# One more slab per scan group of layer one is split into high and low parts

## What was changed

The slab of the fourth step (number 3) of each of layer one's eight scan groups is no longer whole. ScalarE and VectorE split it in the group's first step (three slabs ahead), and TensorE multiplies it in 24 matmuls of parts. Slab 6 stays whole.

```diff
-        WHOLE = (3, 6)
+        WHOLE = (6,)
 
         def whole(s):
 
             return S_GROUP <= s < S_GB and (s - S_GROUP) % 8 in WHOLE
```

## What the kernel has to compute

```python
u = _rms_norm(x, mix_norm[i])
proj = u @ w_in[i]
p_glu, p_z, p_xbc, p_dt, p_gate = jnp.split(proj, splits, axis=-1)
y_a = _conformer_branch(p_glu, ...)   # gate, 31-tap depthwise convolution, norm, matmul
y_b = _ssd_branch(p_z, p_xbc, p_dt, ...)   # 5-tap convolution, chunked scan in 8 groups, norm, matmul
g_a, g_b = jnp.split(jax.nn.sigmoid(p_gate + gate_bias[i]), 2, axis=-1)
x = x + (g_a * y_a + g_b * y_b) @ w_o[i]
```

## Baseline

| | before |
|---|---|
| median of 3 runs, us | 1339.09 (1329.61 to 1340.72) |
| profiled execution, us | 1327.1 |
| its span on the slowest core, us | 1325.4 |
| TensorE busy | 1261.4 us, 95% |
| VectorE busy | 924.0 us, 70% |
| ScalarE busy | 689.8 us, 52% |
| chain that ended last | PE 51%, DVE 9%, DMA 4%, ACT 3% |

### Profiler output for the unedited kernel

How to read it: one execution, slowest core, us unless ns; L and a number is a source line. 1 busy time by engine, 2 the same in 40 slices (tenths; PEclk the granted TensorE clock), 3 DMA queues, 4 the chain that set the end, 5 groups by cost and what they waited for, 6 DMA issues and landing times.

```text
span 1325.4 us, 24038 instructions; the slowest of 8 cores (1319.0 to 1325.4 us)
## 1 busy us (share of the span) xinstructions
PE 1261.4 (95%) x9344; PEld 1096.6 (83%) x9344; DVE 924.0 (70%) x1854; ACT 689.8 (52%) x1195; POOL 55.9 (4%) x108
## 2 busy tenths in 40 slices
PE   6999999799999999999999999999998999999986
PEld 5999998799888889999999999999994367774421
DVE  5656578799999999766756568656677388882110
ACT  6534357567776776556534347434353236765211
POOL 2011500200000000000000000000000010000000
PEclk9999999799999999999999999999998999999998
DMA  8788754434443346555666646665559999568997
GB/s 271 203 259 239 220 165 154 142 140 147 169 150 139 128 159 207 175 158 151 201 181 185 193 144 218 188 183 184 181 154 300 331 313 329 189 189 274 323 325 260
DMA packets 78081, 272.35 MB, mean 205 GB/s; under 512 B 10128, under 2 KB 11488, under 8 KB 77968
## 3 DMA queue, kind: packets, MB, share of 16 engines
q1 hardware_dynamic: 72752, 257.46, 61.1%
q0 software_dynamic: 5072, 13.35, 3.1%
q10 hardware_dynamic: 144, 0.00, 0.0%
HBM read 263.89 MB, written 6.88 MB: 204 GB/s over the span
## 4 chain that ended last, share of the span: by engine, by line
PE 51%; DVE 9%; DMA 4%; ACT 3%; issue 2%; DVEq 0%; ACTq 0%
PE bank L1869 33%; PE bank L2141 8%; PE bank L2055 6%; DMA wtail<-in_slabs 3%; DVE wlo L1324 2%; DVE cacc L1527 2%; DVE bc L1553 1%; DMA late_slots<-in_slabs 1%; ACT whi L820 1%; PE bank L2147 1%; PE bank L2179 1%; DVE M L1574 1%; PE bank L2010 1%; ACT L811 0%; DVE acc L1335 0%
## 5 line engine op out<-in xcount | busy, mean ns | idle before, releaser
L1324 DVE TENSOR_TENSOR wlo<-wraw,whi 128x1024 fp32r<-128x1024 f32 x297 | 362.4, 1220 | 51.0 <-ACT whi L820 50.9
L1869 PE MATMUL bank<-uhi,whi 128*128 128x256 f32 x1280 | 372.3, 291 | 15.8 <-DVE ulo L1389 10.1
L820 ACT ACTIVATE whi<-wraw 128x1024 fp32r<-128x1024 f32 x297 | 312.0, 1051 | 107.4 <-PE bank L1869 107.3
L1869 PE MATMUL bank<-ulo,whi 128*128 128x256 f32 x1280 | 364.8, 285 | 0.0
L1869 PE MATMUL bank<-uhi,wlo 128*128 128x256 f32 x1280 | 364.7, 285 | 0.0
L1869 PE MATMUL bank<-hhi,whi 128*128 128x256 f32 x1008 | 286.9, 285 | 3.5 <-DVE hlo L1418 1.8
L1869 PE MATMUL bank<-hlo,whi 128*128 128x256 f32 x1008 | 285.2, 283 | 0.0
L1869 PE MATMUL bank<-hhi,wlo 128*128 128x256 f32 x1008 | 285.2, 283 | 0.0
L1869 PEld LDWEIGHTS bank<-uhi,whi 128*128 128x128 f32 x1280 | 248.1, 194 | 21.6 <-DVE ulo L1389 10.1
L1869 PEld LDWEIGHTS bank<-ulo,whi 128*128 128x128 f32 x1280 | 248.3, 194 | 1.1
L1869 PEld LDWEIGHTS bank<-uhi,wlo 128*128 128x128 f32 x1280 | 248.2, 194 | 0.0
(11 more groups left out here) (342 smaller groups left out, 1416.1 us busy)
## 6 DMA issues: line engine op xcount, KB each, us to landing
wraw<-in_slabs SPq DMA_DIRECT2D x292, 512.0 KB, 4.4
wtail<-in_slabs SPq DMA_DIRECT2D x120, 512.0 KB, 9.8
late_slots<-in_slabs SPq DMA_DIRECT2D x30, 512.0 KB, 14.9
far_slots<-in_slabs SPq DMA_DIRECT2D x21, 512.0 KB, 10.8
wraw<-in_slabs SPq DMA_DIRECT2D x24, 384.0 KB, 3.2
all_image<-cv POOLq DMA_DIRECT2D x7, 512.0 KB, 5.6
front_slot<-in_slabs SPq DMA_DIRECT2D x7, 512.0 KB, 7.8
seg<-all_image POOLq DMA_DIRECT2D x8, 384.0 KB, 3.5
```

The costliest lines, as they stand in the source:

```text
L820: a_.activation(whi[:, t % RING, :], wraw[:, t % RAWS, :], ACT.Copy).then_inc(hi_ready, 1)
L1324: v_.tensor_tensor(wlo[:, t % RING, :], wraw[:, t % RAWS, :], f32(whi[:, t % RING, :]), ALU.subtract).then_inc(lo_ready, 1)
L1869: ins = t_.matmul(out[:, 0:w.stop - w.start], a[:, slot, cols], b[:, at + k, w], start=start and k == 0 and a is whi and b is hi, stop=sto ...
```

## A guess before measuring

The prediction took VectorE to set the length of layer one's scan groups, with TensorE less than 1 us per group behind. Eight groups 0.9 us longer, some 7 us, net 5 to 8 on 1339, gave 1346 us, between 1335 and 1354.

## On the chip

New time over old: 1.0077, so slower.

| | before | after |
|---|---|---|
| median of 20 runs, us | 1328.97 | 1342.81 |
| lowest run, us | 1326.97 | 1333.55 |
| ratio | | 1.0077, 95% interval 1.0042 to 1.0112 |
| cores that kept their clock, mean span, us | 1322.6 (8 cores, profiled execution) | 1331.3 (136 core spans, 20 runs) |

The account below looks back on a forecast made before the run.

Parts of the forecast that it names:

- VectorE limits, TensorE's saving is idle time: Layer one's scan groups: VectorE sets the length; TensorE's 0.59 us less per group, 4.7 over eight, mostly becomes idle time.
- The price of the subtraction: Layer one's scan groups: VectorE's added 1.22 us, less about 0.3 us of fillable idle time, lengthens each group by 0.9 us.
- The sum: Layer one's eight scan groups: 0.9 us longer each, some 7 us in all; net 5 to 8 us on 1339 us.
- The last group's lag may be caught up: After the scan groups VectorE falls to 29.81 of 40 us, so a lag of a microsecond or two may be caught up.
- The starting point: Whole kernel: the time before the change was taken as 1339 us.
- The strongest way to no loss: Slabs split three ahead carry VectorE's lag, worked off only after 520 us; TensorE's 4.7 us come out, giving 1335 us.

## Review

### Why the prediction was right in its direction and mechanism, and where it was off

The prediction was a loss of 0.5%, 1346 us in a range of 1335 to 1354. Measured were 1342.8 against 1329.0 us, 0.8% slower (interval 0.4 to 1.1%).

**The main cause.** In layer one's scan groups VectorE is full: 39.7 of every 40 us, before and after. The change hands it one 1.22 us subtraction (the making of a low part) more per group, and a group grows from 31.05 to 32.19 us at full clock. With the subtraction alone taken out of the changed kernel, the group is 31.05 us again. With the slab of the seventh step split in place of the fourth's, so that the subtraction stands behind the decay product M that TensorE waits for, it is 32.18 us: the sum counts, not the place. Each group's M matmuls mark its place in time. Six of the eight added subtractions fall between the first M and the seventh; six times 1.14 us are 6.8 us of the 8.3 us by which undisturbed cores became slower.

**VectorE limits, TensorE's saving is idle time: right.** The 0.59 us that three matmuls of parts save against a whole-float slab were forecast to be mostly waited away. With the subtraction out, the group is 31.05 us long as in the kernel before, and TensorE's wait for M was 0.57 us longer.

**The price of the subtraction: this step failed in its size.** The forecast took off about 0.3 us of VectorE's idle time per group that the 1.22 us could fill, and came to 0.9 us. A group grew by 1.14 us, and no idle time was filled: in a group's distance of the kernel before VectorE is busy 30.80 of 31.05 us, with the change 31.94 of 32.19, idle 0.25 us in both. The missing 0.08 us are overlap. VectorE starts its next instruction 1.13 us after a subtraction's start; two neighbours in the changed kernel, core 6:

```profile
464.39 1.22 DVE L1324 TENSOR_TENSOR wlo<-wraw,whi 128x1024 fp32r<-128x1024 f32 x1
465.52 0.69 DVE L1584 TENSOR_TENSOR yz<-bank,yz 128x512 f32<-128x512 f32 x1
```

The sum still came near, 7 us forecast and 6.8 measured, by luck: it counted eight groups at 0.9 us where six paid 1.14. The other two subtractions stand ahead of the first M, which starts no earlier (272.0 us, below) when they are left out.

**"The last group's lag may be caught up": not shown.** From the eighth M to the end the mean of the undisturbed cores fell by 1.2 us, but the cores of one execution lie 6 us apart there, and on core 6 it rose by 2.0.

**What the sum did not have.** The first M matmuls start 2.7 us later (means of undisturbed cores, 269.4 and 272.1 us; core 6 by itself starts no later). TensorE waits ahead of them for a DMA of the scan's operands (`seg`), 8.7 instead of 6.8 us. DMA issues from 249 to 262 us on core 6 (KB each, median us to landing), before:

```profile
seg<-all_image POOLq DMA_DIRECT2D x3, 384.0 KB, 3.4
```

and after:

```profile
seg<-all_image POOLq DMA_DIRECT2D x3, 384.0 KB, 4.0
wraw<-in_slabs SPq DMA_DIRECT2D x2, 512.0 KB, 4.1
```

Two loads of weights now run beside that chain, on every core. In kernel.py the raw buffer of a split slab is free once its low part is made, that of a whole slab only when TensorE has multiplied it, so the next loads are issued earlier. On the undisturbed cores the operand load that ends TensorE's wait took 4.5 instead of 3.5 us, and the last of the writes ahead of it 6.0 instead of 5.0. With the subtraction out, the two loads and the late start (272.0 us) stayed. With the slab split but its buffer held and the slab multiplied whole there were no such loads, and the start was at 270.2 us; with the seventh slab split in place of the fourth, none and 270.0. On one more chip (means of four cores) the starts were 271.1 us in the kernel before, 274.3 with the change and 272.0 with the seventh slab split, with the two loads in the changed kernel alone. So the late start goes with the earlier loads; that they cause it is argued, as no run moved them alone.

**The starting point.** The forecast stood on 1339 us, the median of three runs; over twenty it is 1329. The medians are 13.8 us apart, of which 8.3 us show on cores that kept their clock; the forecast increase was 5 to 8 us. That the measured time came near the forecast one is luck: a start 10 us too high and an increase some 7 us too small made up for each other.

**The strongest way to no loss** was that VectorE falls behind unnoticed, as slabs are split three ahead, and makes up for it after the groups. It didn't happen at full clock: from the second M to the seventh VectorE idles 0.25 us per group in either kernel, so each subtraction lengthens its group at once. A smaller loss came about in a way that the prediction lacked: where the granted clock was 0.81 in the scan groups, TensorE was the full engine (40.0 of 40 us), and VectorE had about 1 to 4 us of 40 to spare. There a kernel that splits the slab as well, but multiplies it whole, took 34.27 us per group and one with one whole slab fewer took 33.27 us. With the seventh slab split in place of the fourth, cores at that clock were 2.3 us faster than the kernel before (1337.4 against 1339.7 us), and cores at full clock 5.1 us slower (1328.3 against 1323.2, few spans). At a clock of 0.91 to 0.95 a group took 31.76 us in the kernel before and 32.19 with the change. That the change itself would gain at 0.81 in the scan groups is argued from these and not measured.

The length of the subtraction was taken from the trace, 1220 ns. The Trainium skill, page "VectorE: DVE Perf Modes", section on the TRN2 errata, gives (N + 151)/0.96 ns for a float32 tensor_tensor add, an estimate of 1224 ns at 1024 columns; the trace of this subtraction agrees.

### What to carry to other kernels

Where an engine that works in order is full for several groups on end, count what a change adds to it at its full price, wherever in the group it stands and whatever another engine saves; a short wait on the other side (0.63 us here) shows which engine leads. Trading work between two nearly equal engines pays only on the side of the fuller one, so first measure which it is in that stage, and at which granted clock. Count in which groups the added work lies (here six of eight paid), and look at which buffers come free earlier and what loads that starts. Take the base from as many runs as can be had: three gave 1339 us where twenty gave 1329.

### What the runs showed of the hardware

The granted clock of single cores fell to 0.81 of full speed for a long stretch and came back while TensorE stayed full. Core 0 and core 4 of the changed kernel's profiled execution, windows (stretch, length, busy PE, PEld, DVE, ACT, POOL, clock, DMA share, GB/s):

```profile
120.00:160.00 40.00, 40.00 (x302) 40.00 (x302) 23.72 (x34) 15.37 (x20) 17.53 (x31) 0.81 0.74 219
```

```profile
120.00:160.00 40.00, 40.00 (x335) 39.86 (x334) 24.54 (x36) 16.20 (x20) 8.41 (x14) 1.00 0.78 239
```

Core 0 did 302 matmuls where core 4 did 335. In that execution cores 0 and 1 fell, from about 70 to 230 us, from the feed-forward stage on; cores 2 and 3 of the same die did not. On another chip the fall came at about 265 us, in the second scan group behind TensorE's wait for the scan's operands, and ended at about 430 us, on four or all eight cores of the profiled executions. It turned the fuller engine of the scan groups from VectorE into TensorE, and with it the sign of a change like this one. What sets it off, no run here shows.

The Trainium skill, page "TensorE: Matmul & The Clock Gate", Part 1, tells of a peak-current limit that takes a whole die to 13/16 of the clock (0.81) and holds it there while the load lasts. The level agrees with these rows. The extent doesn't: here two cores of a die fell alone, and the clock was back at 1.00 from 235 to 240 us (0.96 and 0.97 from 230 to 235) while TensorE was busy 4.9 to 5.0 of 5 us.
